# Reordering helper-engine work beside TensorE in a three-layer transformer forward pass

### What is the reference?

```python
def first_block(x, c, ...):
    mod = silu(c) @ w_ada + b_ada            # six vectors of 1024
    sh1, sc1, g1, sh2, sc2, g2 = split(mod, 6)
    mix = token_mixer(modulate(x, sh1, sc1), ...)   # indexer top-k attention | gated conv, @ w_out
    x = layer_norm(ALPHA * x + g1 * mix, ln1_g, ln1_b)
    ff = swiglu(modulate(x, sh2, sc2), w_gate, w_up, w_down)
    return layer_norm(ALPHA * x + g2 * ff, ln2_g, ln2_b)

# second part, for layer k = 1 (GLA) and k = 2 (differential attention)
x = x + mixer_k(rms_norm(x, norm_mix), ...)
x = x + swiglu_2(rms_norm(x, norm_ffn), w_in, w_out)
x = x + sigmoid(rms_norm(x, ple_norm) @ ple_w_gate) * (p @ ple_w_proj)
...
```

### What does the change do?

- Modulation parts 4 and 5 are multiplied ahead of the keys' rope and no longer behind the queries' rope. On the DMA queue, the second slab of `w_out` comes one part earlier.
- `second_fold` runs after tile 1 of the second slab of `out0`, not after tile 3 of the first.
- In the second layer norm, ScalarE scales the residual in place and squares the result one tile behind. Before, it squared the scaled value in one operation (scale and bias inside), and scaled the residual in a later pass, which goes away.
- The slab behind the small z slab is loaded once TensorE has finished the z product (`z_done`), not once the low part of z is there.
- The second slabs of `gla_v` and `out2` are split by the ordinary scheme inside their phases. The quarters of the first `out2` slab are split at heads 3 to 6 (ScalarE) and 4 to 7 (VectorE), and the root and squares of the first pairs move with them.
- In `ple`, the first six of eight products of sigmoid and projection go from VectorE to GpSimd, and the quarters of the second gate slab are split behind the first root and not ahead of it.

```diff
             sem("gate_in"), sem("up_in"), sem("silu_done"), sem("prod_done"), sem("acthi_ready"), sem("actlo_ready"))
-        ple_in, ple_sig = sem("ple_in"), sem("ple_sig")
+        ple_in, ple_sig, ple_prod = sem("ple_in"), sem("ple_sig"), sem("ple_prod")
         pw_in, pw_hi_ready, pw_lo_ready, pp_done = sem("pw_in"), sem("pw_hi_ready"), sem("pw_lo_ready"), sem("pp_done")
...
         EVICT_FIRST = ("out0", "out1", "out2", "ple_gate1", "ple_gate2")
-        DONE_BEFORE = {"gla_v": 4, "out2": 2, "out0": 4, "gate_up0": 4, "gate_up1": 2, "gate_up2": 2, "diff_q": 2}
+        DONE_BEFORE = {"out0": 4, "gate_up0": 4, "gate_up1": 2, "gate_up2": 2, "diff_q": 2}
...
             elif first and ph.name in ("ple_gate1", "ple_gate2"):
-                each = (0, 0, 0, 0)
+                each = (1, 0, 0, 0) if act else (0, 0, 0, 0)
             elif ph.name in EVICT_FIRST:
...
             if at.i == 0 and ph.name in ("ple_gate1", "ple_gate2"):
-                return {0: (3,)}.get(t, ()) if act else {0: (2,), 1: (3,)}.get(t, ())
+                return {0: (1, 2, 3)}.get(t, ()) if act else {0: (0, 1), 1: (2, 3)}.get(t, ())
             if ph.name in ("ple_gate1", "ple_gate2"):
...
-        reader_done = {"split": lo_ready, "mod": mod_done, "kv": kv_done, "direct": tile_done, "pe": z_lo_ready}
+        reader_done = {"split": lo_ready, "mod": mod_done, "kv": kv_done, "direct": tile_done, "pe": z_done}
         block = ctx.enter_context(nc.Block())
...
                       ("in_hc", 0): [*parts(10, 11, 12, 13), lambda: load_out(0), *parts(14, 15, 16, 17)],
-                      ("in_gb", 0): [*parts(18, 19, 20), lambda: load_out(1), *parts(21, 22, 23)],
+                      ("in_gb", 0): [*parts(18, 19), lambda: load_out(1), *parts(*range(20, 24))],
                       ("gate_up0", 0): parts(24, 25),
...
+                for t in range(KT - 2):
+                    me.next(ple_sig)
+                    if t == 0:
+                        pool.wait_ge(pp_ready[k - 1], 4)
+                    if t >= 2:
+                        pool.wait_ge(ple_added, KT * (k - 1) + t - 1)
+                    me.did(pool.tensor_tensor(tl(prod, t % 2), tl(sg, t % 2), pp(k, t), ALU.mult), ple_prod)
+                    if k == 1 and t:
+                        square(t - 1)
+                me.seen(ple_sig, 2)
                 if k == 1:
-                    for t in range(KT):
-                        square(t)
+                    square(KT - 3)
+                    square(KT - 2)
+                    square(KT - 1)
                 if k == 1:
...
                 g, b = (fold[:, 16:24], fold[:, 24:32]) if n == 0 else (A("ln2_g", 0, 8), A("ln2_b", 0, 8))
-                for t in range(KT):
-                    if squares:
-                        me.did(act.activation(tl(sq, t), tl(res, t), ACT.Square, bias=b[:, t:t + 1],
-                                              scale=g[:, t:t + 1]), sq_ready)
-                    else:
+                for t in range(KT + 1):
+                    if t < KT:
                         me.did(act.activation(tl(res, t), tl(res, t), ACT.Identity, bias=b[:, t:t + 1],
                                               scale=g[:, t:t + 1]), res_ready)
+                    if squares and t:
+                        me.again(res_ready, less=int(t < KT))
+                        me.did(act.activation(tl(sq, t - 1), tl(res, t - 1), ACT.Square), sq_ready)
...
             ahead(PH["gla_q"], At(0), 3)
-            scale_residual(1, False)
             gemm("gla_k")
...
-            for q in range(4):
-                ahead(PH["gla_v"], At(0), q)
             gemm("gla_v", v_evac, gla_after)
...
             def ple(k):
-                for q in range(3):
-                    ahead(PH[f"ple_gate{k}"], At(0), q)
                 root(X[0], T, 1.0 / D, 1, rstd[:, 0:T])
...
                     act.wait_ge(ple_in, n + 1)
-                    wait(act, ple_added, KT * (k - 1) + m - 1)
+                    wait(act, ple_prod, (KT - 2) * (k - 1) + min(m - 1, KT - 2) if m else (KT - 2) * (k - 1))
                     act.activation(tl(sg, t % 2), tl(gt, t % 2), ACT.Sigmoid).then_inc(ple_sig, 1)
...
                         me.did(ins, exp_done)
-                if i == 5:
-                    squares((0,), d_o, d_nsq)
+                if i in (5, 7):
+                    squares((i // 2 - 2,), d_o, d_nsq)
                 if i >= 1:
...
                     take_values({2: 1, 5: 2, 7: 3}[i])
-                if 3 <= i <= 5 or i == 7:
-                    ahead(*OUT2, min(i - 3, 3))
-                if i == 7:
+                if 3 <= i <= 6:
+                    ahead(*OUT2, i - 3)
+                if i == 6:
                     pair_root(0, X[1])
-                    squares((1,), d_o, d_nsq)
             wait(act, tile_done, PH["diff_v"].tile0 + 4)
...
             pair_root(2, X[0])
-            ahead(PH["out2"], At(0), 0)
             high_parts_of(4, 5)
             pair_root(3, X[1])
-            ahead(PH["out2"], At(0), 1)
             high_parts_of(6, 7)
...
             me.did(dve.memset(v3(upad[:, :], 4)[:, :, 0:2], 0.0))
-            for n in range(4):
+            for n in range(6):
                 modulate_part(n)
...
             rope_queries(5, X[2], "sin_i")
-            modulate_part(4)
-            modulate_part(5)
             BLOCKS = ((0, 0, P), (1, P, 2 * P))
...
                 low_between(PH["out0"], at, t)
-                if (at.i, t) == (0, 3):
+                if (at.i, t) == (1, 1):
                     second_fold()
...
             def ple(k):
-                for q in range(2):
-                    low(PH[f"ple_gate{k}"], At(1), q)
                 root()
...
                 def add(t):
-                    if t == 0:
+                    if t >= KT - 2:
                         dve.wait_ge(pp_ready[k - 1], 4)
-                    dve.wait_ge(ple_sig, KT * (k - 1) + t + 1)
-                    me.link(dve.tensor_tensor(tl(prod, t % 2), tl(sg, t % 2), pp(k, t), ALU.mult))
+                        dve.wait_ge(ple_sig, KT * (k - 1) + t + 1)
+                        me.link(dve.tensor_tensor(tl(prod, t % 2), tl(sg, t % 2), pp(k, t), ALU.mult))
+                    else:
+                        me.next(ple_prod)
                     me.did(dve.tensor_tensor(tl(res, t), tl(res, t), tl(prod, t % 2), ALU.add), ple_added)
...
-                if d:
-                    for q in range(4):
-                        low(PH["gla_v"], At(1), q)
                 me.next(lg_ready)
...
                     low(*VALUES, 2 + i)
-                if 4 <= i <= 6 or i == 8:
-                    low(*OUT2, min(i - 4, 3))
+                if 4 <= i <= 7:
+                    low(*OUT2, i - 4)
             for g in range(1, 4):
                 make_pair(g)
-                if g > 1:
-                    low(PH["out2"], At(1), g - 2)
                 low_pair(g)
```

### Where does the old version spend its time?

How to read it: one execution, slowest core, us unless ns; L and a number is a source line. 1 busy time by engine, 2 the same in 40 slices (tenths; PEclk the granted TensorE clock), 3 DMA queues, 4 the chain that set the end, 5 groups by cost and what they waited for, 6 DMA issues and landing times.

```text
span 1084.9 us, 20420 instructions
## 1 busy us (share of the span) xinstructions
PE 1045.9 (96%) x7985; PEld 983.2 (91%) x7985; DVE 731.6 (67%) x1155; ACT 553.1 (51%) x946; POOL 207.5 (19%) x227
## 2 busy tenths in 40 slices
PE   5999998999999999999999999999998999999998
PEld 5677787999999988989999999998976999999998
DVE  5697767676745786768656655686787766564565
ACT  2223466544554594527645443566566764454443
POOL 0000013323321101013233320121210223332010
PEclk9999999999999989999999999999999999999999
DMA  9993452577656544602655456663330464644661
GB/s 351 400 373 125 155 195 78 175 240 260 208 155 185 165 155 155 215 20 91 220 187 200 133 153 179 243 223 134 123 133 3 154 233 157 219 141 128 193 208 40
DMA packets 183587, 192.78 MB, mean 178 GB/s; under 512 B 5913, under 2 KB 143426, under 8 KB 183522
## 3 DMA queue, kind: packets, MB, share of 16 engines
q1 hardware_dynamic: 182512, 191.15, 52.0%
q0 software_dynamic: 144, 0.52, 0.2%
q10 hardware_dynamic: 866, 0.21, 0.1%
HBM read 190.83 MB, written 1.05 MB: 177 GB/s over the span
## 4 chain that ended last, share of the span: by engine, by line
PE 56%; DVE 5%; ACT 3%; issue 1%; POOL 0%; DVEq 0%; POOLq 0%; ACTq 0%
PE gemm L2205 16%; PE gemm L2207 16%; PE gemm L2206 16%; DVE wlo L1461 1%; PE aux L2693 1%; ACT whi L897 1%; PE aux L2813 1%; PE aux L2743 1%; PE aux L2205 1%; DVE prod L1935 1%; PE aux L2207 1%; PE aux L2206 1%; PE gemm L2796 0%; PE aux L2749 0%; DVE state L2061 0%
## 5 line engine op out<-in xcount | busy, mean ns | idle before, releaser
L1461 DVE TENSOR_TENSOR wlo<-raw,whi 128x1024 fp32r<-128x1024 f32 (+1 forms) x308 | 353.4, 1191 | 62.5 <-ACT whi L897 61.8
L2205 PE MATMUL gemm<-ohi,whi 128*128 128x256 f32 x1376 | 389.1, 283 | 3.7 <-issue 1.1
L2206 PE MATMUL gemm<-olo,whi 128*128 128x256 f32 x1376 | 386.6, 281 | 0.0
L2207 PE MATMUL gemm<-ohi,wlo 128*128 128x256 f32 x1376 | 384.7, 280 | 0.0
L897 ACT ACTIVATE whi<-raw 128x1024 fp32r<-128x1024 f32 (+1 forms) x308 | 276.5, 963 | 59.6 <-PE gemm L2207 47.5
L2205 PEld LDWEIGHTS gemm<-ohi,whi 128*128 128x128 f32 x1376 | 259.8, 189 | 7.3 <-issue 3.2
L2206 PEld LDWEIGHTS gemm<-olo,whi 128*128 128x128 f32 x1376 | 259.9, 189 | 0.6 <-issue 0.5
L2207 PEld LDWEIGHTS gemm<-ohi,wlo 128*128 128x128 f32 x1376 | 259.9, 189 | 0.0
L2207 PE MATMUL gemm<-acthi,wlo 128*128 128x256 f32 x528 | 147.7, 280 | 0.0
L2205 PE MATMUL gemm<-acthi,whi 128*128 128x256 f32 x528 | 147.7, 280 | 0.0
L2206 PE MATMUL gemm<-actlo,whi 128*128 128x256 f32 x528 | 147.3, 279 | 0.0
(11 more groups left out here) (379 smaller groups left out, 1558.1 us busy)
## 6 DMA issues: line engine op xcount, KB each, us to landing
raw<-in_ffn_w_in SPq DMA_DIRECT2D x44, 1024.0 KB, 6.7
raw<-in_ffn_w_out SPq DMA_DIRECT2D x32, 704.0 KB, 5.3
part<-in_w_ada SPq DMA_DIRECT2D x32, 512.0 KB, 9.5
raw<-in_gla_w_in SPq DMA_DIRECT2D x6, 2048.0 KB, 8.4
raw<-in_diff_w_in SPq DMA_DIRECT2D x6, 2048.0 KB, 8.0
raw<-in_w_gate SPq DMA_DIRECT2D x11, 1024.0 KB, 6.3
raw<-in_w_up SPq DMA_DIRECT2D x11, 1024.0 KB, 8.5
raw<-in_w_down SPq DMA_DIRECT2D x16, 704.0 KB, 5.5
```

The source lines that it names most:

```text
L1461: dve.tensor_tensor(wlo[hslot][:, q * w:(q + 1) * w], src[:, q * w:(q + 1) * w], whi[hslot][:, q * w:(q + 1) * w].bitcast(F32), ALU.subtra ...
L2205: pe.matmul(dst, st_hi, mv_hi, start=start, stop=False)
L2206: pe.matmul(dst, st_hi, mv_lo, start=False, stop=False)
L2207: return pe.matmul(dst, st_lo, mv_hi, start=False, stop=stop_)
```

### What were the times without the change?

| | |
|---|---|
| median of 3 runs | 1085.65 us (1085.21 to 1086.66) |
| profiled execution, own time | 1086.66 us |
| its span | 1084.9 us |
| TensorE busy, mean granted clock | 1045.9 us (96%), 0.991 |
| VectorE busy | 731.6 us (67%) |
| ScalarE busy | 553.1 us (51%) |
| GpSimd busy | 207.5 us (19%) |
| HBM traffic | 192.78 MB, 178 GB/s |

### What did the forecast say?

TensorE, busy for 96% of the span, was taken to set the time, leaving only short waits to win. 1085.65 - 3.0 - 2.0 - 1.0 + 2.0 = 1081.65 us; predicted 1081.7 us, between 1076.5 and 1087.0.

### Faster or slower?

| | before | after |
|---|---|---|
| median of 4 runs each | 1085.43 us (1084.42 to 1086.66) | 1099.46 us (1097.71 to 1101.12) |
| span of the profiled execution | 1084.9 us | 1099.7 us |
| TensorE busy, mean granted clock | 1045.9 us, 0.991 | 1052.9 us, 0.987 |
| VectorE, ScalarE, GpSimd busy | 731.6, 553.1, 207.5 us | 730.8, 552.3, 221.2 us |

The account below looks back on a forecast made before the run.

Parts of the forecast that it names:

- TensorE sets the time, only its short waits count: Whole kernel: TensorE is busy for 96% of the span, so only its short waits, about 39 us, can be won.
- Two parts move into VectorE's idle gap of 5.40 us: 3.0 us faster: Indexer stage, before the first rope product: if landed by 44 us, scores come 3 us earlier; worth 3.0 us.
- Ple: relieves VectorE, but TensorE hardly waits there: 1.0 us: Ple and out0: products moved to GpSimd and later folding relieve VectorE, though TensorE hardly waits there; worth 1.0 us.
- The later folding: Out0: folding moved later relieves VectorE; counted with the ple products in one term worth 1.0 us.
- Differential attention: 2.0 us faster: Between a value copy and the statistics matmul's squares: a ScalarE copy and a root leave the path; worth 2.0 us.
- GLA start: costs 2.0 us: GLA start: separate scalings and squares bring the sum of squares 1.7 us later, the value slab 0.3 us; costs 2.0 us.
- The named way to a slower kernel: Moved parts not landed at 44 us hold up the rope, and the GLA start costs twice as much: near 1088.5 us.

### Why was the prediction wrong?

The forecast was 1081.7 us; the kernel took 1099.46 us. The main cause of the 14.0 us is three pieces of helper work put where VectorE, which runs in order, holds up what TensorE needs next: two modulation parts moved early, so that they wait for a DMA; one part whose load now comes behind a 2 MB load; and, in the gated embedding ("ple"), two weight subtractions, with the ScalarE copies that they need, moved from a gap to behind it, into a full stretch. (A weight slab is split in two steps: ScalarE copies its rounded high part, VectorE subtracts to get the low part.) Each alone, added to the kernel before, cost 3.3, 3.3 and 6.7 us. With these three undone in the changed kernel, it took 1087.82 us beside 1086.11 us for the kernel before (ratio 1.0012).

**"TensorE sets the time, only its short waits count."** Right as a reading of the page, where it is busy for 96% of the span, but used one-sidedly: the waits that were there bound what can be won, not what can be lost. The same nearly full TensorE loses every microsecond that a helper is late, and some more by its clock. In the changed kernel, after 1.9 us without matmuls around 130 us, the granted clock was 0.50 from 135 to 140 us, the 1.2 GHz level, where 13 matmuls ran in 5 us. The Trainium skill (TensorE: Matmul & The Clock Gate, What's actually happening) says that the granted clock is set by how busy the engine has been. This fall behind idle time agrees with it, but the price is not the same each time: with only the ple split moved, TensorE was idle for 2.85 of the 5 us from 730 us on and kept a clock of 1.00 in the next 5 us.

**"Two parts move into VectorE's idle gap of 5.40 us: 3.0 us faster."** This is the first step that failed, and its condition was named: landed by 44 us. No row stood behind that time. Part 4 landed at 47.6 us, and the DMA queues were full there (a DMA share of 1.04 and 413 GB/s from 45 to 50 us in the changed kernel). VectorE sat in front of the part for 3.45 us (5.78 us with this edit alone), and the rope product came 3.8 us later, at 52.85 us and not 49.08. Not all of that is the landing: the first operation on the part took 2.26 us, where others of its kind took 0.49 us, while GpSimd worked on the rope beside it. This edit alone cost 3.3 us, ratio 1.0030 (1.0016 to 1.0044). The 2.4 us wait of TensorE for the logits, which was to be won, did shrink, to 0.8 us; more than that was paid before it, in a new wait of 2.4 us for the rope and a lower clock behind it.

**What the sum left out: the order of two loads.** The prediction gave the earlier load of the second slab of `w_out` no term. It now stands in front of modulation part 20 on one queue. VectorE waits 3.97 us for that part where it had waited 0.19 us, and behind it in program order stand a head's reciprocal, the scaled logits and the transposes on TensorE, which waits 1.9 us for them and then runs at the lower clock. This edit alone cost 3.3 us, ratio 1.0030 (1.0014 to 1.0046). Both head edits taken back in the changed kernel brought the ratio from 1.0129 to 1.0050.

**"Ple: relieves VectorE, but TensorE hardly waits there: 1.0 us."** The observation is right and the conclusion is not. TensorE hardly waited because VectorE was just fast enough: in the kernel before it is busy for 4.93 to 4.97 us of every 5 us from 710 to 725 us. The change puts two subtractions of the gate slab's split, together 2.35 us, and the three ScalarE copies ahead of them, behind the root. The subtractions had run while VectorE waited for that root. With this placing alone it idled there, 3.29 us up to the root and 2.04 us more for a ScalarE copy, in all 3.8 us more than in the kernel before, and had no slack behind it to catch up. How much the copies and how much the subtractions cost was not run apart. TensorE waited for the gate slab in both ple phases, for 1.0 us each with this edit alone and for 1.5 and 1.4 us in the changed kernel. Behind the first of the two phases it also waited for the last operand of the next one, for 2.8 us with this edit alone and 2.6 us in the changed kernel. The placing alone cost 6.7 us, ratio 1.0062 (1.0045 to 1.0078), the largest single part. The relief was nil: with the six products on GpSimd and nothing else changed, the ratio was 1.0000 (0.9987 to 1.0014). VectorE's subtraction for the next operand took 0.97 us beside GpSimd and not 0.48, and its work for a tile took 1.76 us without the product where it had taken 1.75 us with it. The Trainium skill gives such a rule (SBUF — State Buffer, Who interferes with whom): an instruction of VectorE with two inputs in SBUF contends with one of GpSimd that reads SBUF. The durations agree; no run here separates it from another cause. The later folding beside the first block's output product, in the same item of the sum, brought nothing either: in the three profiled kernels that have it TensorE waited 2.3 or 2.4 us for the sum of squares behind that product, in the others 1.8 or 1.9 us.

**"Differential attention: 2.0 us faster."** The mechanism was right for one half: the 1.6 us wait for the squares is gone, but the squares now hold up a value copy by 0.5 us (TensorE's wait for it grew from 1.51 to 2.05 us), so the gain at the heads was 1.3 us by the traces. It was given back at the output product of this stage: all four subtractions of the second slab now run in one piece from 864.3 to 868.9 us, ahead of the reading of the first tiles, and TensorE, which waits for that reading, waits 1.0 us and is back at 13.0 us behind, where it had been ahead of the stage. The execution of the changed kernel with the head undone shows the same: 4.2 us behind, 2.9, and 4.2 again. This part was not run by itself.

**"GLA start: costs 2.0 us."** The term was for eight scalings added to eight squares on ScalarE, and for a later value slab. The traces say 1.0 us. TensorE's wait for the sum of squares rose from 0.8 to 1.4 us and not by 1.7, because the adding up on VectorE had started only when the copies ahead of it were done, so most of the longer ScalarE pass ran beside it. From the MLP's end to behind the GLA start the changed kernel falls from 6.4 to 7.1 us behind, and the late value slab adds 0.3 us (a wait of 1.2 us where it was 0.8). It was not run by itself.

**The other side.** The named way to a slower kernel, 1088.5 us, had two halves. The unlanded parts came true (3.3 us alone); a gap at the GLA start twice as long as counted did not (1.0 us and not 4.0). Its two sister cases, the load order (3.3 us) and the placing of the ple split (6.7 us), were not named. The range ended at 1087.0 us, below its own named way and 12.5 us below the measured time.

### What carries over to other kernels?

Before work is moved into a helper engine's idle gap, look for what the moved instruction itself waits for, a DMA or another engine's copy; in an in-order engine that wait delays everything behind it, and the time of landing has to be read from the trace. The absence of waits on the busy engine says nothing of the slack of the engines that feed it: read their busy share in short stretches around the change, as 99% there (4.93 to 4.97 us of 5) meant that the moved work came out at the far end in full. And a load put one place earlier in a queue is a load of another tensor put later: price it by who consumes that one, and when.

### What did the runs show of the hardware?

Short idle times of TensorE can cost more than themselves: with the parts early and nothing else, it was idle for 2.1 us of the stretch from 50 to 55 us and for 1.1 us of the next, and was granted 0.72 and 0.59 of its clock from 55 to 60 and from 60 to 65 us. They do not always: with the ple split moved and nothing else, 2.85 us of idle time from 730 to 735 us were followed by a clock of 1.00. And VectorE and GpSimd slow each other down. A product of 128x256 on GpSimd took 0.74 us while VectorE waited and 1.20 us beside a busy one. On VectorE, the subtraction that makes the low part of an operand took 0.48 us, and 0.97 us when it started while a GpSimd product ran. The first operation on a modulation part took 2.26 and 1.63 us where GpSimd worked on the rope, and 0.47 to 0.49 us elsewhere in the changed kernel.
